# A fused decoder layer on eight cores: pass boundaries, the order of two ScalarE operations, and the last down steps

**Trace summary.** One profiled execution on the slowest core, in us unless ns is written; L12 is line 12 of the kernel. 1 busy time (PEld: TensorE's weight loads), 2 busy tenths in 40 slices (PEclk: granted clock), 3 DMA queues, 4 the chain that ended last, 5 costly groups with the idle time before them and its releaser, 6 DMA issues.

```text
span 3748.0 us, 51789 instructions; the slowest of 8 cores (3715.0 to 3748.0 us)
## 1 busy us (share of the span) xinstructions
PE 3322.7 (89%) x19364; PEld 1647.7 (44%) x19364; DVE 1506.3 (40%) x2566; ACT 919.2 (25%) x2179; POOL 169.1 (5%) x301
## 2 busy tenths in 40 slices
PE   5837888988988896997999999999899999999983
PEld 2413444444444443443555555555444444444431
DVE  3411556656567563553222222222114335233445
ACT  2201445545445452222111111111120001200001
POOL 1000000000000000111000000000000000000011
PEclk9978999999999998998999999999999999999996
DMA  9375622324124106446444333445235345543568
GB/s 185 109 96 84 105 42 31 49 38 52 34 30 53 21 10 182 167 167 113 85 78 81 70 70 70 77 83 96 90 87 130 93 118 172 145 127 96 151 205 286
DMA packets 321602, 372.71 MB, mean 99 GB/s; under 512 B 54382, under 2 KB 279150, under 8 KB 309884
## 3 DMA queue, kind: packets, MB, share of 16 engines
q0 software_dynamic: 165200, 112.66, 23.1%
q1 hardware_dynamic: 156156, 256.73, 21.3%
HBM read 387.32 MB, written 107.47 MB: 132 GB/s over the span
## 4 chain that ended last, share of the span: by engine, by line
PE 75%; DVE 8%; DMA 6%; ACT 5%; issue 3%; another core or an unknown queue 2%; SPq 1%; DVEq 0%; ACTq 0%; POOL 0%; POOLq 0%
PE bank L1085 25%; PE bank L1215 24%; PE bank L642 13%; PE bank L1009 5%; PE bank L441 4%; ACT Sm L780 3%; DVE nm L865 2%; DVE Sm L862 2%; DMA f0b<-f0d 2%; ACT PT L791 1%; PE bank L686 1%; DMA wa<-w_in 1%; PE bank L630 1%; PE bank L718 1%
## 5 line engine op out<-in xcount | busy, mean ns | idle before, releaser
L1215 PE MATMUL bank<-wd,un 128*128 128x512 bf16 x4352 | 959.3, 384 | 44.4 <-DVE facc L1262 31.8
L1085 PE MATMUL bank<-hT,wu 128*128 128x436 bf16 (+1 forms) x5120 | 943.7, 348 | 14.3 <-DMA wu<-w_up 14.3
L642 PE MATMUL bank<-hT,ring 128*128 128x512 bf16 (+1 forms) x3840 | 757.3, 353 | 1.3 <-ACT pst L467 1.3
L1085 PEld LDWEIGHTS bank<-hT,wu 128*128 128x128 bf16 x5120 | 501.1, 98 | 456.7 <-issue 17.3
L1215 PEld LDWEIGHTS bank<-wd,un 128*128 128x128 bf16 x4352 | 429.3, 99 | 574.4 <-issue 73.8
L1262 DVE TENSOR_TENSOR facc<-bank,facc 128x512 f32<-128x512 f32 x476 | 326.0, 690 | 551.2 <-PE bank L1215 551.2
L1118 DVE TENSOR_TENSOR ut<-rt 128x436 bf16<-128x436 f32 (+1 forms) x320 | 195.7, 612 | 762.3 <-ACT rt L1102 762.3
L642 PEld LDWEIGHTS bank<-hT,ring 128*128 128x128 bf16 x3840 | 340.5, 100 | 335.0 <-issue 17.2
L1102 ACT ACTIVATE rt<-bank 128x436 f32<-128x436 f32 (+1 forms) x320 | 170.4, 533 | 793.1 <-PE bank L1085 793.1
L780 ACT ACTIVATE Sm<-Sm,nm 128x257 f32<-128x257 f32 x544 | 270.1, 498 | 370.6 <-DVE nm L865 370.6
L1009 PE MATMUL bank<-wo,mixT 128*128 128x512 bf16 x1088 | 242.4, 384 | 28.2 <-DMA wo<-wob 28.2
(11 more groups left out here) (105 smaller groups left out, 1483.0 us busy)
## 6 DMA issues: line engine op xcount, KB each, us to landing
un<-ud SPq DMA_DIRECT2D x64, 1024.0 KB, 5.6
ud<-ut SPq DMA_DIRECT2D x64, 544.0 KB, 3.2
wu<-w_up POOLq DMA_DIRECT2D x32, 1024.0 KB, 11.7
wd<-w_down POOLq DMA_DIRECT2D x16, 2048.0 KB, 15.7
ring<-w_in POOLq DMA_DIRECT2D x24, 1024.0 KB, 12.5
x1d<-xo SPq DMA_DIRECT2D x17, 1024.0 KB, 4.9
x1b<-x1d SPq DMA_DIRECT2D x17, 1024.0 KB, 12.0
xin<-xp SPq DMA_DIRECT2D x16, 1024.0 KB, 8.1
```

The source lines that it names most:

```text
L642: ins = nc.tensor.matmul(out, lhsT=ring[:, slot(n), k, cl * 128:(cl + 1) * 128], rhs=hT[:, k, tok], start=(k == 0), stop=(k == 15))
L1085: ins = nc.tensor.matmul(bank[n % 6][:, 0:w], lhsT=wu[:, fp % NW, k, f * 128:(f + 1) * 128], rhs=hT[:, k, t0:t0 + w], start=(k == 0), stop ...
L1215: ins = nc.tensor.matmul(bank[m % 8][:], lhsT=un[:, i % 4, k, (b - b0) * 128:(b - b0 + 1) * 128], rhs=wd[:, n % 2, k, q * 512:(q + 1) * 51 ...
```

**Timings so far.**

| what | us |
|---|---|
| measured, median of 3 | 3795.09 (3739.96 to 4249.2) |
| the profiled execution's own time | 3749.04 |
| span of its slowest core (core 4) | 3748.0 |
| busy in it: TensorE matmul, VectorE, ScalarE | 3322.7, 1506.3, 919.2 |
| mean granted clock of the cores | 0.960 to 0.968 |
| first and last matmul of the output projection (L1009) | 1451.0 and 1726.3 |
| from one step of A2 to the next (chain of waits, 401.50 to 416.16) | 14.66 |
| PT copy, in A2 (L791), x136 | 1.002 each |
| the one DMA `wob<-w_out`, issue to landing | 81.8 |
| TensorE's wait for the first `un` in B2 | 12.6 |
| busy share of DMA in the last slice of 40 | 0.8, at 286 GB/s |

**Task.**

```python
def decoder_layer(x, attn_fn, u_hist, pos0, ...):
    h = rmsnorm(x, norm_attn_pre)
    q, k, v, u, ga, gp = split_proj(h, w_in)            # 2048 -> 7680
    a, k_state, v_state = attn_fn(q, k, v)              # window 128, softmax with sinks
    p, u_state = pool_branch(u_hist, u, pos0, w_pool, pool_scale)   # causal means of 2, 4, 8, 16
    mixed = jax.nn.sigmoid(ga) * a + jax.nn.sigmoid(gp) * p
    x = x + rmsnorm(jnp.einsum('btd,de->bte', mixed, w_out), norm_attn_post)
    h2 = rmsnorm(x, norm_mlp_pre)
    f = jnp.einsum('btf,fd->btd', jnp.square(jax.nn.relu(jnp.einsum('btd,df->btf', h2, w_up))), w_down)
    x = x + rmsnorm(f, norm_mlp_post)
    return x, k_state, v_state, u_state
```

**Patch.** The staging tile `ustg` gets two slots. The DMA `wob<-w_out` is cut into 16, one behind each of 16 weight loads of A2. ScalarE copies the transposed probabilities (`pt_out`) ahead of a half-step's exponentials. The first two quarters of `wob` and the first `mixT` are loaded inside A2; A3 takes a quarter of the weight for both blocks of a pair before the next quarter, and its last two blocks are transposed inside B1. Loads of `wu` start inside A3's last tile, and the first four of `un` inside B1. The last two down steps alternate by tiles of four blocks.

```diff
-    ustg = A("ustg", [128, 512], F32)
+    ustg = A("ustg", [128, 2, 512], F32)
...
-        nc.gpsimd.dma_start(out=wob, in_=w_out).then_inc(*M.up("wob", 0, 16))
...
-                    if (half, b) != (0, 15):
-                        dve.wait_ge(*M.at("uout", (half, 15) if b == 16 else (0, 16)))
-                    nc.vector.tensor_copy(out=ustg[:], in_=src[:]).then_inc(*M.up("ustg", (half, b)))
+                    if half == 1:
+                        dve.wait_ge(*M.at("uout", (0, 16)))
+                    nc.vector.tensor_copy(out=ustg[:, b - 15, :], in_=src[:]).then_inc(*M.up("ustg", (half, b)))
...
+            if NW <= n < NW + 16:
+                r = n - NW
+                nc.gpsimd.dma_start(out=wob[blk(r), :], in_=w_out[blk(r), :]).then_inc(*M.up("wob", r, 16))
...
+            if STEPS[s] == ("n", 14, 0):
+                sp.wait_ge(*M.at("w_free", 20))
+                sp.wait_ge(*M.at("wob", 15))
+                load_wo(0, 0)
+                load_wo(0, 1)
+            if STEPS[s] == ("n", 15, 0):
...
+                load_mix(0)
+            if STEPS[s] == ("n", 15, 1):
+                sp.wait_ge(*M.at("w_free", 21))
+                load_wo(1, 0)
+            if STEPS[s] == ("n", 15, 3):
+                sp.wait_ge(*M.at("w_free", 22))
+                load_wo(1, 1)
...
-            exps(s + 1, 0)
             pt_out(s, 1)
             if not has_units(s):
                 kh_out(STEPS[s][1], 0)
+            exps(s + 1, 0)
             tanh("ga", s, ta, tas)
-            exps(s + 1, 1)
             if not has_units(s):
                 kh_out(STEPS[s][1], 1)
+            exps(s + 1, 1)
             tanh("gp", s, tb, tbs)
...
+    MT = [(0, 2), (2, 1)] + [(2 * i + 1, 2) for i in range(1, 8)]
+    OUT = [(i, b, q) for i, (b0, nb) in enumerate(MT) for q in range(4) for b in range(b0, b0 + nb)]
...
+    def load_wo(q, h):
+        rows = slice(8 * h, 8 * h + 8)
+        nc.sync.dma_start(out=wo(q)[:, rows, :], in_=wob[h * 1024:(h + 1) * 1024, q * 512:(q + 1) * 512].rearrange("(kc p) n -> p kc n", p=128)).then_inc(*M.up(f"wo{q}h{h}", 0, 16))
...
             if n < NW:
-                pool.wait_ge(*M.at("o_full", (NB - 1, 3)))
+                pool.wait_ge(*M.at("o_full", (NB - 1, n // 2 if n < 4 else 3)))
...
-        pe.wait_ge(*M.at("h2T", (NB - 2, 1)))
-        pe.wait_ge(*M.at("sq_o", 4 * NB - 1))
-        pe.wait_ge(*M.at("o_free", 4 * NB - 1))
+        pe.wait_ge(*M.at("h2T", (13, 1)))
...
+                if fp == 0 and ti in (1, 2):
+                    h2_trans(NB - 3 + ti)
...
+    DOWN = [(n, j) for n in range(14) for j in range(5)] + [(14, 0)]
+    for _j in range(1, 5):
+        DOWN += [(14, _j), (15, _j - 1)]
+    DOWN += [(15, 4)]
...
     def sp_b1():
         for ff in range(64):
             sp.wait_ge(*M.at("u_done", ff))
             nc.sync.dma_start(out=ud[ff], in_=ut[:, ff % 4, :]).then_inc(*M.up(f"ust{ff % 4}", ff, 16))
+            if 40 <= ff < 44:
+                load_u(ff - 40)
...
+        for i, (n, j) in enumerate(DOWN):
+            b0, nb = UN[j]
...
+            if i + 4 < len(DOWN):
+                load_u(i + 4)
+            if n == 13 and j == 0:
...
+                fetch(0)
+                fetch(1)
+            if n == 15:
+                for b in range(b0, b0 + nb):
+                    put_y(b)
+                    if b + 2 < NB:
+                        fetch(b + 2)
```

More of the change, by code:

```diff
@@ L239, in build_once @@
     O = Place(nc, ring_at, end)
-    wo = O("wo", [128, 4, 16, 512], BF16)
-    mixT = O("mixT", [128, 2, 16, 256], BF16)
+    wo01 = O("wo01", [128, 2, 16, 512], BF16)
+    mixT1 = O("mixT1", [128, 16, 256], BF16)
+    assert O.at == free_at
+    mixT0 = O("mixT0", [128, 16, 256], BF16)
+    O.at = free_at + 2 * 2 * NTOK
+    wo23 = O("wo23", [128, 2, 16, 512], BF16)
     xo = O("xo", [128, 2, D], F32)
@@ L246, in build_once @@
     gpost = O("gpost", [128, D], F32)
+    mixT = (mixT0, mixT1)
+    wo = lambda q: wo01[:, q] if q < 2 else wo23[:, q - 2]
     U = Place(nc, ring_at, end)
@@ L352, in put_u @@
             if b == 15:
-                nc.sync.dma_start(out=upo[:, cols], in_=ustg[113:128, :]).then_inc(*M.up("uout", (half, 15), 16))
+                nc.sync.dma_start(out=upo[:, cols], in_=ustg[113:128, 0, :]).then_inc(*M.up("uout", (half, 15), 16))
                 return
             for s in range(DEC_B):
-                nc.sync.dma_start(out=uso[s, 7:15, cols], in_=ustg[8 * s:8 * s + 8, :]).then_inc(*M.up("uout", (half, 16), 16))
+                nc.sync.dma_start(out=uso[s, 7:15, cols], in_=ustg[8 * s:8 * s + 8, 1, :]).then_inc(*M.up("uout", (half, 16), 16))
         load_x(0)
@@ L605, in sp_a2 @@
                 load_pooled(2 if i < 30 else 3)
+            if STEPS[s] == ("n", 14, 0):
[4 more added lines that the diff above has]
+            if STEPS[s] == ("n", 15, 0):
+                sp.wait_ge(*M.at("p_free", 2))
+                sp.wait_ge(*M.at(f"mixst{i % 2}", s))
+                sp.wait_ge(*M.at(f"mixst{(i - 1) % 2}", units[i - 1]))
+                load_mix(0)
[5 more added lines that the diff above has]
+                load_wo(1, 1)
     def pe_a2():
@@ L926, in dve_a2, with load_mix, out_root @@
         mixing(NS - 1)
+    MT = [(0, 2), (2, 1)] + [(2 * i + 1, 2) for i in range(1, 8)]
+    OUT = [(i, b, q) for i, (b0, nb) in enumerate(MT) for q in range(4) for b in range(b0, b0 + nb)]
+    out_no = {(b, q): n for n, (i, b, q) in enumerate(OUT)}
+    tile_of = {b: i for i, b, q in OUT}
+    def load_mix(i):
+        b0, nb = MT[i]
+        nc.sync.dma_start(out=mixT[i % 2][:, :, 0:nb * 128], in_=mixd[:, :, b0 * 128:(b0 + nb) * 128].rearrange("c p t -> p c t")).then_inc(*M.up(f"mixT{i % 2}", i, 16))
+    def load_wo(q, h):
+        rows = slice(8 * h, 8 * h + 8)
+        nc.sync.dma_start(out=wo(q)[:, rows, :], in_=wob[h * 1024:(h + 1) * 1024, q * 512:(q + 1) * 512].rearrange("(kc p) n -> p kc n", p=128)).then_inc(*M.up(f"wo{q}h{h}", 0, 16))
     def pool_a3():
-        for b in range(NB):
+        def out_root(b):
             pool.wait_ge(*M.at("so", b))
@@ L939, in pool_a3, with residual_root @@
             nc.gpsimd.tensor_tensor(out=stat[:, 3, b:b + 1], in0=stat[:, 5, b:b + 1], in1=mhalf[:], op=ALU.pow).then_inc(*M.up("ro", b))
+        def residual_root(b):
             pool.wait_ge(*M.at("s1", b))
@@ L943, in pool_a3 @@
             nc.gpsimd.tensor_tensor(out=stat[:, 2, b:b + 1], in0=stat[:, 1, b:b + 1], in1=mhalf[:], op=ALU.pow).then_inc(*M.up("r1", b))
-    MT = [(2 * i, 2) for i in range(8)] + [(16, 1)]
+        for b0, nb in MT:
+            for b in range(b0, b0 + nb):
+                out_root(b)
+            for b in range(b0, b0 + nb):
+                residual_root(b)
     def sp_a3():
-        sp.wait_ge(*M.at("mixst0", units[-2] if len(units) % 2 == 0 else units[-1]))
-        sp.wait_ge(*M.at("mixst1", units[-1] if len(units) % 2 == 0 else units[-2]))
         sp.wait_ge(*M.at("g_full", ("wp", NS - 1)))
@@ L954, in sp_a3 @@
         sp.wait_ge(*M.at("mix", NS - 1))
-        sp.wait_ge(*M.at("wob", 0))
         sp.wait_ge(*M.at("pt", 2 * len(units) - 1))
[L958 to L963, removed]
+        load_wo(2, 0)
+        load_wo(2, 1)
+        nc.sync.dma_start(out=gpost[:], in_=gb_d[0:1, :].to_broadcast([128, D])).then_inc(*M.up("gpost", 0, 16))
+        load_wo(3, 0)
+        load_wo(3, 1)
         def load_x(b):
@@ L970, in load_x @@
             nc.sync.dma_start(out=xo[:, b % 2, :], in_=xrows(b)).then_inc(*M.up(f"xo{b % 2}", b, 16))
[L972 to L975, removed]
         load_x(0)
         load_x(1)
+        sp.wait_ge(*M.at("mixst0", units[-2] if len(units) % 2 == 0 else units[-1]))
+        sp.wait_ge(*M.at("mixst1", units[-1] if len(units) % 2 == 0 else units[-2]))
         load_mix(1)
@@ L981, in sp_a3, with h2_trans @@
             nc.sync.dma_start(out=x1d[blk(b), :], in_=xo[:, b % 2, :]).then_inc(*M.up(f"x1st{b % 2}", b, 16))
-            if b % 2 == 0 and b // 2 + 2 < len(MT):
-                load_mix(b // 2 + 2)
+            i = tile_of[b]
+            if b == MT[i][0] and i >= 1 and i + 1 < len(MT):
+                l0, ln = MT[i - 1]
+                sp.wait_ge(*M.at("o_full", (l0 + ln - 1, 3)))
+                load_mix(i + 1)
             if b + 2 < NB:
                 load_x(b + 2)
+    def h2_trans(b):
+        pe.wait_ge(*M.at("h2n", b))
+        for h in range(2):
+            if b > 0:
+                pe.wait_ge(*M.at("h2T", (b - 1, h)))
+            for c in range(8):
+                ins = nc.tensor.transpose(bank16[6 + h][:, c * 128:(c + 1) * 128], h2n[:, (8 * h + c) * 128:(8 * h + c + 1) * 128], identb[:])
+            ins.then_inc(*M.up("h2_full", (b, h)))
     def pe_a3():
@@ L989, in pe_a3 @@
         pe.wait_ge(*M.at("g_free", ("wp", NS - 1)))
[L991 to L1001, removed]
-            pe.wait_ge(*M.at(f"mixT{i % 2}", i))
[L1003 to L1012, removed]
@@ L1013, in pe_a3 @@
-        h2_trans(NB - 1)
-    def act_a3():
[L1016 to L1027, removed]
```

(193 more changed lines are left out.)

**After the run.** Faster: a run takes 3.8% less time than it did.

The changed kernel takes 0.9616 of the time of the kernel before (95% interval 0.9593 to 0.9639): 3597 us against 3740 us at the lowest, faster by 143 us. Forecast were 3508 us, with a range from 3445 to 3590. Disturbed executions (one die at a lower clock) lift the medians of several kernels here, the changed one's to 3663.39 us; ratios leave them out, and where no ratio is given the lowest time stands.

The account below looks back on a forecast made before the run. TensorE was taken to set the time wherever not kept waiting, and DMA the tail; removed waits and tail savings of 66 + 80 + 35 + 24 + 12 + 24 = 241 us led from 3749 to 3508 us, 8 in 10 between 3445 and 3590.

Parts of the forecast that it names:

- The large DMA at the end of the first pass: A1: TensorE's 60.3 and about 10 us waits behind the copy of u go, both reasons being removed; about 66 us.
- Copying the probabilities ahead of the exponentials: A2: the copy fits while ScalarE waits for the maxima, removing TensorE's 82.1 us of waits; 80 us with sample steps.
- The doubt about VectorE's loop: A2: the loop of maxima, exponentials and normalising then has little slack and may keep some of the 80 us.
- The boundary of the attention pass and the output projection: Between A2 and A3: 43 us without a matmul in the chain; two weight quarters already there, so some 35 us won.
- The output projection: A3: no separate term; with the gap behind, forecast 38 us shorter: 14 from the boundary before, 24 from that behind.
- The boundary of the output and the up projection: Into B1: TensorE's waits of 10.9 and 14.3 us go; 24 us.
- The first loads of the down projection: The first `un` loads, started inside B1, give 12 us.
- the tail: End of down projection: alternating starts the `f0b` fetches some 28 us sooner, VectorE also stands on a fetch; 24 us.
- The forecast's way to the other side: w_out pieces and early loads delay A2's weights and stores, VectorE's loop keeps 80 us: about 3760 us; slower given 0.01.

**Why the prediction was right in four stretches and wrong in the sum.**

The forecast was 3508 us from a sum of six savings, 241 us; the kernel came to 3597 us, below the 3740 us before it but outside the range of 3445 to 3590. It became faster mainly by two things: ScalarE copies the probabilities ahead of the exponentials (74.6 us), and no 8 MB DMA is under way at the end of the first pass (65 us there, some 60 in the whole). It missed the forecast mainly by one: in the output projection the load of the next `mixT` was given out too late, which cost 71 us.

**The large DMA at the end of the first pass** (forecast 66 us, measured 74.1). With it cut up alone, the kernel before took 0.9841 of its time and its first pass ended at 305.4 instead of 370.6 us. The forecast named the single staging slot and the DMA as two reasons that both go. They are not equals: with the two slots alone the kernel took 3743.9 us beside 3745.4, because TensorE then stood 60.0 us behind ScalarE, whose staging of k and v waited 72.4 us for a store behind the same DMA. (Its first pass still ended 14 us sooner, but the time of the whole does not show it.) The Trainium skill (DMA: Bandwidth & Descriptors, Queues, rings and completion order) says that a DMA's semaphore increment lands only after every earlier write of the same DMA engine, across its queues. The trace agrees: SyncE gave out three stores of at most 128 KB each from 212.1 to 215.3, up to 8 us behind the 8 MB, and the two engines that waited for two of them went on at 289.5 and 289.8, as the large one ended (207.4 + 81.8). Whether that rule or mere sharing of the DMA engines holds them back was not tried.

**Copying the probabilities ahead of the exponentials** (forecast 80 us with the waits at the sample steps). With the copy alone put back, the attention pass took 74.6 us more and the kernel 0.9815 instead of 0.9616 of the time before. This is the largest single part of the gain, and the step held: ScalarE had been idle for 2.7 us on average until the maxima came, and a copy of 1.0 us fits there. The doubt about VectorE's loop was fair but small: the wait for normalised probabilities grew from 5.5 to 13.6 us in all. TensorE still waits 25.2 us for the copy, at 16 places; no run shows why there.

**The boundary of the attention pass and the output projection** (forecast 35 us, of which 21 ahead of the first matmul). The gap from the last gate matmuls to the first output matmul went from 21.1 to 2.5 us, close to the forecast. The other 14 us were too much. The forecast read the 43 us in which the chain has no matmul as time that could be won, but the chain runs through the loads there: TensorE worked for 15 us of the last 22.5 and stood for 7.5, waiting for quarters of the weight. Those waits are gone, so 26 us of waits were won and not 35.

**The output projection** was the step that failed. The forecast took its waits for what they had been and only subtracted; it did not ask what the change does to the loads inside the pass. Two edits meet there. Before, the load for the tile after next stood behind the residual of a tile's first block, and it was given out 31 us ahead of its first matmul. In the changed kernel the load for the next tile stands there. And a weight quarter now serves both blocks of a pair, so that residual comes at the tile's end and not in its middle. The load behind it is given out when TensorE has run dry: 70.1 us in seven waits, and some 12 us more because matmuls after such a wait begin at half clock (granted clock 0.50; mean 395 against 384 ns). That either edit alone would have done no harm is what the times suggest, and was not run. With that one load given out ahead of the residual's wait, the kernel took 0.9415 of the time before and the pass with the gap behind it 291 instead of 362 us. This is the main cause of the missing gain: 71 of the 97.5 us by which that stretch missed.

**The boundary of the output and the up projection** (forecast 24 us) failed too, for another reason. The change gave the first loads of w_up an earlier condition, but not an earlier place: in GpSimd's program they stand behind the roots (the norms' inverse square roots) of the last block, so they were given out 9.5 us after the last output matmul and TensorE waited 26.5 us for them, where the forecast had that wait at nothing; before, it had stood there for 10.9 us (h2n) and 14.3 us. Given out ahead of the last tile's roots as well, they made the kernel 3510 us (0.9364), and 10.5 us of the wait stayed because the load now took 30.1 us to land instead of 16.8, in the midst of other traffic.

**The first loads of the down projection** (forecast 12, measured 10.2) and **the tail** (forecast 24, measured 24.1) held. With the last steps in order again the down projection took 1036.9 instead of 1013.8 us. The reasoning for the tail, an earlier start of a train of fetches that takes 9 us a block, is what the two traces show: it began 31.5 us sooner and became 8 us longer. That DMA alone sets those 9 us is not shown, as each fetch also waits for VectorE to finish the block two before.

With both loads given out early the kernel comes to 3510 us, near the forecast's 3508, so what was missed was mostly two places in the engines' programs. The nearness is in part luck: in that run the first pass gave 8 us more than forecast, and the output projection with the gap behind it 29 us where 38 were forecast. The forecast's way to the other side, pieces of w_out that hold back the ring of weights, did not come: the attention pass with the pieces alone took 1083.5 us against 1080.4.

Some 10 us of the attention pass's gain are made up neither by the copy's place (74.6) nor by the gap (18.6). The copy of the sample keys ahead of the second exponentials is likely most of it: with only the copy of the probabilities put back, a wait of 12.7 us for those keys was still gone, while one for the masked scores had grown from 2.4 to 8.3 us. It was not run alone.

**What to carry to other kernels.**

When a change alters the order in which pieces of a pass fall due, go once through every load of that pass and ask behind which event it is given out, and when that event now comes: an event in the middle of a tile can move to its end, and a load for the tile after next can become one for the next. A looser wait on a DMA does nothing while an earlier instruction in the same engine's program still holds it back; read the program's order of the issuing engine together with the condition. And before a buffer is doubled against a wait for a store, look at what else was in flight: if one large DMA holds every small one, a second buffer moves the wait to the next engine, and cutting up or moving that DMA takes it away.

**What the runs showed of the hardware.**

Two stores of 128 KB and 30 KB, given out by SyncE 5 and 8 us after an 8 MB DMA from GpSimd, landed only with it, 77 and 74 us later, though they were on another queue. The small one (`upo`) took 7.1 us with the large DMA gone, and stores of 128 KB elsewhere in the same trace (`mixd`) 1.7 us at the median.

Five loads of w_up given out together land late together: the median from issue to landing was 39.0 us there, and 11.4 us over all 32 loads. Given out 20 us ahead of the end of the output matmuls, in traffic, instead of 9.5 us behind it, the first one landed only 16 us sooner against that end.
